# Hybrid decoder trunk with expert retrieval: raw tokens into the products, norms applied behind them, and the first heads routed one by one

**Trace summary.** One profiled execution on the slowest core, in us unless ns is written; L12 is line 12 of the kernel. 1 busy time (PEld: TensorE's weight loads), 2 busy tenths in 40 slices (PEclk: granted clock), 3 DMA queues, 4 the chain that ended last, 5 costly groups with the idle time before them and its releaser, 6 DMA issues.

```text
span 1701.0 us, 10790 instructions
## 1 busy us (share of the span) xinstructions
PE 1298.0 (76%) x3104; PEld 593.2 (35%) x3104; DVE 1114.0 (65%) x2502; ACT 318.0 (19%) x773; POOL 628.1 (37%) x530
## 2 busy tenths in 40 slices
PE   7988988686976576878797675788797767666666
PEld 3444434332432232433343232444343222222222
DVE  1114787655469996556548999566549998565665
ACT  0212132111111122122111212122121221111111
POOL 1001332332424443434333433444434445455442
PEclk9999999898987888989899787999898778888888
DMA  9925999999999999999999999999999999999996
GB/s 383 413 95 223 422 421 421 409 408 423 421 418 380 375 358 415 416 421 421 422 416 419 370 348 422 390 421 421 420 422 404 364 379 360 413 404 415 411 408 258
DMA packets 92635, 660.43 MB, mean 388 GB/s; under 512 B 10432, under 2 KB 10704, under 8 KB 14240
## 3 DMA queue, kind: packets, MB, share of 16 engines
q0 software_dynamic: 74576, 539.34, 78.3%
q1 hardware_dynamic: 18000, 120.40, 17.3%
HBM read 658.65 MB, written 1.05 MB: 388 GB/s over the span
## 4 chain that ended last, share of the span: by engine, by line
PE 37%; DMA 33%; DVE 21%; issue 6%; ACT 1%; POOL 1%; DVEq 0%; SPq 0%; POOLq 0%
DMA rows<-in_peer_uv,experts 32%; PE moe L658 20%; PE ring L406 14%; DVE rows L1146 7%; DVE x L1129 5%; DVE work L1019 1%; ACT diag L829 1%; POOL rows L372 1%; DMA w_ring<-in_hy_w_out 1%; DVE work L1092 1%; DVE work L1090 1%; DVE side_e L1095 1%; PE ring L399 1%; DVE top_i L1025 1%; DVE top_i L1017 1%
## 5 line engine op out<-in xcount | busy, mean ns | idle before, releaser
L658 PE MATMUL moe<-rows,diag 128*128 128x512 f32 x1536 | 837.1, 703 | 361.2 <-ACT diag L829 360.9
L372 POOL DMA_INDIRECT rows<-in_peer_uv,experts x512 | 620.0, 1211 | 1031.4 <-PE moe L658 515.0
L1146 DVE CUSTOM_DVE_ANT_0 rows<-rows,h 128x1024 f32<-128x1024 f32 x512 | 616.1, 1224 | 406.9 <-DMA rows<-in_peer_uv,experts 405.7
L658 PEld LDWEIGHTS moe<-rows,diag 128*128 128x128 f32 x1536 | 338.4, 227 | 835.3 <-ACT diag L829 415.8
L406 PE MATMUL ring<-w_ring,work 128*128 128x512 f32 x608 | 271.3, 600 | 4.5 <-DMA w_ring<-in_hy_w_out 3.0
L822 ACT ACTIVATE gelus<-dots 128x4 f32<-128x4 f32 x128 | 26.3, 205 | 1043.6 <-DVE dots L1146 1043.6
L406 PEld LDWEIGHTS ring<-w_ring,work 128*128 128x128 f32 x608 | 115.7, 193 | 146.6 <-issue 141.8
L1129 DVE SCALAR_TENSOR_TENSOR x<-rows,pick_w,x 128x1024 f32<-128x1024 f32 x128 | 164.1, 1282 | 0.0
L829 ACT ACTIVATE diag<-ident,pick_w 128x128 f32<-128x128 f32 x384 | 126.3, 391 | 141.6 <-DVE pick_w L1157 141.6
L670 ACT ACTIVATE work<-ring 128x512 f32<-128x512 f32 (+2 forms) x128 | 69.7, 579 | 135.9 <-PE ring L406 115.6
L406 PE MATMUL ring<-rows,work 128*128 128x512 f32 x160 | 71.2, 603 | 1.9 <-ACT work L670 1.2
(11 more groups left out here) (121 smaller groups left out, 587.0 us busy)
## 6 DMA issues: line engine op xcount, KB each, us to landing
w_ring<-in_peer_w_q SPq DMA_DIRECT2D x32, 1024.0 KB, 9.2
w_ring<-in_hy_w_in SPq DMA_DIRECT2D x24, 1024.0 KB, 13.6
rows<-in_hy_w_in SPq DMA_DIRECT2D x16, 1024.0 KB, 27.0
w_ring<-in_hy_w_out SPq DMA_DIRECT2D x12, 1024.0 KB, 15.5
rows<-in_peer_uv,experts POOLq DMA_INDIRECT x512, 9.7
w_ring<-in_mla_w_out SPq DMA_DIRECT2D x8, 1024.0 KB, 13.8
w_ring<-in_mla_w_down SPq DMA_DIRECT2D x8, 704.0 KB, 12.8
w_ring<-in_mla_w_q_up SPq DMA_DIRECT2D x6, 768.0 KB, 12.3
```

Of the source, the lines that this page charges most:

```text
L372: pool.indirect_dma_start(rows[:, slot, :], None, a["peer_uv"], bass.IndirectOffsetOnAxis(experts[:, u % 2, p:p + 1], 0)).then_inc(rows_la ...
L658: last = nc.tensor.matmul(moe[:, c * BANK:(c + 1) * BANK], diag[:, group % 2, k, :], rows[:, slot, D + c * BANK:D + (c + 1) * BANK], start ...
L1146: last = nc.vector.tensor_tensor_reduce(out=rows[:, slot, 0:D], in0=rows[:, slot, 0:D], in1=h[:, u % 2, :], scale=1.0, scalar=0.0, op0=ALU ...
```

**Timings so far.**

| what | value |
|---|---|
| time, median of 3 runs | 1701.87 us (1696.3 to 1707.16) |
| profiled execution, its own time | 1702.78 us |
| its span | 1701.0 us |
| busy: PE / DVE / ACT / POOL | 76% / 65% / 19% / 37% |
| indirect gathers of expert rows | 512, 539.34 MB, 78.3% of the 16 engines' span |
| all HBM reads | 658.65 MB |
| moved over the span | mean 388 GB/s |
| moved in 188 to 460 us | 418 GB/s |
| moved in 880 to 1030 us (around the end of unit 1) | 386 GB/s |

**Reference program.**

```python
def rmsnorm(x, g):
    y = xf * lax.rsqrt(jnp.mean(xf * xf, axis=-1, keepdims=True) + NORM_EPS)
    return (y * g.astype(jnp.float32)).astype(x.dtype)
...
def gmlp_retention_mixer(h, w_in, gm_v_norm, gm_w_s, gm_b_s, ret_norm, w_out):
    proj = h @ w_in
    a_u, a_v, r_q, r_k, r_v, r_g = jnp.split(proj, HY_SPLITS, axis=-1)
    y_a = chunk_gating_mlp(jax.nn.gelu(a_u, approximate=False), jax.nn.gelu(a_v, approximate=False),
                           gm_v_norm, gm_w_s, gm_b_s)
    q = rope(r_q.reshape(b, s, RET_HEADS, RET_QK_DIM))
    k = rope(r_k.reshape(b, s, RET_HEADS, RET_QK_DIM))
    y_b = retention(q, k, r_v.reshape(b, s, RET_HEADS, RET_V_DIM))
    y_b = rmsnorm(y_b, ret_norm.reshape(RET_HEADS, RET_V_DIM)).reshape(b, s, RET_V_WIDTH)
    y_b = jax.nn.silu(r_g) * y_b
    return jnp.concatenate([y_a, y_b], axis=-1) @ w_out
...
def peer(h, w_q, sub_keys, u_tab, v_tab):
    qry = (xt @ w_q).reshape(t, PEER_HEADS, 2, PEER_HALF)
    scores = jnp.einsum('thpd,pkd->thpk', qry, sub_keys).astype(jnp.float32)
    top_s, top_i = lax.top_k(scores, PEER_TOPK)
    cand = top_s[:, :, 0, :, None] + top_s[:, :, 1, None, :]
    best_s, best_c = lax.top_k(cand.reshape(t, PEER_HEADS, PEER_TOPK * PEER_TOPK), PEER_TOPK)
    i1 = jnp.take_along_axis(top_i[:, :, 0], best_c // PEER_TOPK, axis=-1)
    i2 = jnp.take_along_axis(top_i[:, :, 1], best_c % PEER_TOPK, axis=-1)
    experts = i1 * PEER_N_KEYS + i2
    gates = jax.nn.softmax(best_s, axis=-1).astype(h.dtype)
    act = jax.nn.gelu(jnp.einsum('td,thkd->thk', xb, u_tab[eb]), approximate=False)
    return jnp.einsum('thk,thkd->td', gb * act, v_tab[eb])
...
    for layer in range(DEPTH):            # layer 0: hybrid mixer, layer 1: latent attention (mla)
        h = rmsnorm(x, norm_mix[layer])
        x = x + (gmlp_retention_mixer(h, ...) if layer % 2 == 0 else mla(h, ...))
        h = rmsnorm(x, norm_ffn[layer])
        x = x + peer(h, peer_w_q[layer], peer_sub_keys[layer], peer_u[layer], peer_v[layer])
    return rmsnorm(x, final_norm)
```

**Change tried.**

- The projections of a unit take the transposed raw tokens, each row of the transpose scaled by the norm's gain on the way out of PSUM. The inverse root of the mean square is a scale at the evacuation of the product, a factor in the rotation, or (for the routing) a scale in the gates' exponential. `h` is still made before the experts' dot products.
- The gain of the retention norm is applied at the evacuation of the transposed `y`; the out-projection starts with the retention half, before the gMLP half is mixed.
- In unit 0 the routing goes in steps of one, one, two, two and two heads, with its first step right behind the first scores, and ahead of the queries of the others. The picks' row buffers 2 to 8 hold query weights at first, and each gather waits only for its own buffer.
- Unit 1's first products no longer run ahead of the first group of picks.
- TensorE takes 2, 3 or 4 of the four picks of a group, by unit and group; the vector engine takes the rest.

```diff
+ROUTE_AT = (18, 20)
+EARLY_STEPS = (2, 3, 2, 2)
+
+
+def steps_of(u):
+
+    pairs = [(h, h + 2) for h in range(0, PH, 2)]
+    return [(0, 1), (1, 2)] + pairs[1:] if u == 0 else pairs
+
+
+STEPS_BEFORE = [sum(len(steps_of(v)) for v in range(u)) for u in range(UNITS)]
+
+G_MIX, G_FFN = (0, 16), (8, 24)
+G_RET, G_LAT, G_ALL = 32, 40, 45
+
+
+def te_picks_of(u, g):
+
+
+    if u == 0:
+        return 4 if g >= 23 else 2 if 10 <= g < 18 or g < 10 and g % 2 else 3
+    if g >= 22 and u < LAYERS * BLOCKS - 1 or g < 7:
+        return 4
+    return 3
+
+
+TE_PICKS = [te_picks_of(u, g) for u in range(UNITS) for g in range(GROUPS)]
...
-            names += ["in0", "in1", "mix0", "mix1", "yT0", "yT1", "yT2", "yT3", "out0", "out1"]
+            names += ["in0", "in1", "yT2", "yT3", "out0", "mix0", "mix1", "out1", "yT0", "yT1"]
...
+        if u == 0:
+            names += ["fT0", "q0", "q1", "fT1", "qT0", "qT1", "sc0", "sc1",
+                      "q2", "qT2", "q3", "sc2", "qT3", "q4", "sc3", "qT4", "sc4"]
+        else:
+            names += ["fT0", "fT1", "q0", "qT0", "q1", "sc0", "qT1", "q2", "sc1", "qT2", "q3", "sc2", "qT3", "sc3"]
...
         n_first = 2 * len(IN_ORDER) + 8
-        buffer_of = [i % (ROWS + W_SLOTS) if i < n_first else ROWS + (i - n_first) % W_SLOTS for i in range(len(chunks))]
+        n_early = n_first + 8
+        buffer_of = [i % (ROWS + W_SLOTS) if i < n_first else i - n_first + 2 if i < n_early
+                     else ROWS + (i - n_early + 1) % W_SLOTS for i in range(len(chunks))]
+        last_in = [max(i for i in range(n_early) if buffer_of[i] == b) for b in range(ROWS)]
+
+        def wait_chunk_used(eng, i):
+            _, u, name = chunks[i]
+            if name in ("half0", "half1"):
+                eng.wait_ge(out_halves, 2 * u + int(name[4:]) + 1)
+            else:
+                wait_full(eng, u, name)
+
...
-            sp.dma_start(x[:, 0, :], a["x"][0:P, :]).then_inc(x_landed, 16)
-            sp.dma_start(gain_mix[:], a["norm_mix"][0:1, :].broadcast_to([P, D])).then_inc(gain_mix_landed, 16)
+            sp.dma_start(x[:, 0, :], a["x"][0:P, :]).then_inc(x_landed[0], 16)
+            sp.dma_start(gainsT[:], a["gainsT"]).then_inc(gains_landed, 16)
...
-            wait_full(pool, 0, "out1")
             for u in range(UNITS):
                 for p in range(PICKS):
-                    if p % QP == 0:
-                        pool.wait_ge(experts_set, u * QUARTERS + p // QP + 1)
+                    for i, (h0, _) in enumerate(steps_of(u)):
+                        if p == h0 * TOPK:
+                            pool.wait_ge(experts_set, STEPS_BEFORE[u] + i + 1)
...
                     if pick >= ROWS:
                         wait_picks_done(pool, pick - ROWS)
+                    else:
+                        wait_chunk_used(pool, last_in[slot])
...
-                pe.wait_ge(normed, 2 * u + 1)
-                for i in range(2):
-                    transposes(u, f"hT{i}", h[:, u % 2, i * 512:(i + 1) * 512], 4)
-                wait_evac(pe, u, "hT0", "hT1")
-                project(u, "in4", hT, KD)
+                wait_x(u)
+                for i in range(2):
+                    transpose_x(u, f"hT{i}", i)
+                bank = fill(u, "in4")
+                wait_evac(pe, u, "hT0")
+                project_part(bank, hT, 0, KD // 2, 0, KD - 1)
+                wait_evac(pe, u, "hT1")
+                project_part(bank, hT, KD // 2, KD, 0, KD - 1).then_inc(full_of(u, "in4"), 1)
...
-                yield 9
-
+                yield 12
                 pe.wait_ge(v_normed, u + 1)
+                for i in (2, 3):
+                    transposes(u, f"yT{i}", y[:, i * 512:(i + 1) * 512], 4)
+                out0 = fill(u, "out0")
+                wait_evac(pe, u, "yT2", "yT3")
+                project_part(out0, yT, KD, 2 * KD, KD, KD - 1).then_inc(out_halves, 1)
+                yield 13
                 pe.wait_ge(ws_masked, 1)
                 for i in range(2):
                     bank = fill(u, f"mix{i}")
@@ -480,25 +543,28 @@
                         last = nc.tensor.matmul(bank[:, j * GM_D:(j + 1) * GM_D], wsT[:, g, :],
                                                 gm_v[:, g * GM_D:(g + 1) * GM_D], start=True, stop=True)
                     last.then_inc(full_of(u, f"mix{i}"), 1)
-                yield 10
+                out1 = fill(u, "out1")
+                project_part(out1, yT, KD, 2 * KD, KD, KD - 1).then_inc(out_halves, 1)
+                yield 15
                 wait_evac(pe, u, "mix0", "mix1")
-                for i in range(4):
+                for i in (0, 1):
                     transposes(u, f"yT{i}", y[:, i * 512:(i + 1) * 512], 4)
-                for i in range(2):
-                    yield 11 + 2 * i
-                    wait_evac(pe, u, "yT0", "yT1", "yT2", "yT3")
-                    bank = fill(u, f"out{i}")
-                    project_part(bank, yT, 2 * KD, 0, KD)
-                    yield 12 + 2 * i
-                    project_part(bank, yT, 2 * KD, KD, 2 * KD).then_inc(full_of(u, f"out{i}"), 1)
+                wait_evac(pe, u, "yT0", "yT1")
+                project_part(out0, yT, 0, KD, KD, KD - 1).then_inc(full_of(u, "out0"), 1)
+                yield 16
+                project_part(out1, yT, 0, KD // 2, KD, KD - 1)
+                if u == 0:
+                    wait_evac(pe, u, "out0")
+                    transpose_x(u, "fT0", 0)
+                project_part(out1, yT, KD // 2, KD, KD, KD - 1).then_inc(full_of(u, "out1"), 1)
 
...
+                def head_queries(i, k0, k1, w):
+                    bank = fill(u, f"q{i}") if k0 == 0 else ring[:, PRODUCT[u, f"q{i}"] % RING, :]
+                    for k in range(k0, k1):
+                        last = nc.tensor.matmul(bank[:, 0:2 * P], hT[:, k * P:(k + 1) * P],
+                                                w[:, k % 4, i * 2 * P:(i + 1) * 2 * P],
+                                                start=k == 0, stop=k == KD - 1, skip_group_check=True)
+                    return last
+
                 if u == 0:
+
+                    yield at_group
+                    wait_evac(pe, u, "fT0")
+                    w = next_chunk()
+                    for i in range(2):
+                        head_queries(i, 0, KD // 2, w)
+                    wait_evac(pe, u, "out1")
+                    transpose_x(u, "fT1", 1)
+                    w = next_chunk()
+                    wait_evac(pe, u, "fT1")
+                    for i in range(2):
+                        head_queries(i, KD // 2, KD, w).then_inc(full_of(u, f"q{i}"), 1)
                     pe.wait_ge(late_landed, 16 * len(late))
-                pe.wait_ge(normed, 2 * u + 2)
-                for i in range(2):
-                    transposes(u, f"fT{i}", h[:, u % 2, i * 512:(i + 1) * 512], 4)
-                yield at_group + 1
-                wait_evac(pe, u, "fT0", "fT1")
-                queries(0)
-                yield at_group + 2
-                query_transposes(0)
-                queries(1)
-                yield at_group + 3
-                scores(0)
-                query_transposes(1)
-                queries(2)
-                yield at_group + 4
-                scores(1)
-                query_transposes(2)
-                queries(3)
-                yield at_group + 5
-                scores(2)
-                query_transposes(3)
-                yield at_group + 6
-                scores(3)
+                    for i in range(2):
+                        query_transposes(i)
+                    for i in range(2):
+                        scores(i)
+                    queries(2)
+                    query_transposes(2)
+                    queries(3)
+                    scores(2)
+                    query_transposes(3)
+                    queries(4)
+                    scores(3)
+                    query_transposes(4)
+                    scores(4)
...
+            def evacuate_normed(u, name, dst, func=None, width=BANK):
+
+                act.wait_ge(mix_rs_set, u + 1)
+                bank = wait_full(act, u, name)
+                scale = rs[:, u % 2, 0:1]
+                if func is None:
+                    last = nc.scalar.mul(dst, bank[:, 0:width], scale)
+                else:
+                    last = nc.scalar.activation(dst, bank[:, 0:width], func, scale=scale)
+                last.then_inc(evac_of(u, name), 1)
+
+            def scale_blocks(u, name, dst, gain, count):
+
+                bank = wait_full(act, u, name)
+                act.wait_ge(gains_landed, 16)
+                for j in range(count):
+                    last = nc.scalar.mul(dst[:, j * P:(j + 1) * P], bank[:, j * P:(j + 1) * P], gainsT[:, gain + j:gain + j + 1])
+                last.then_inc(evac_of(u, name), 1)
+
...
+            def take_exp(u, i):
+
+                h0, h1 = steps_of(u)[i]
+                act.wait_ge(h_set, u + 1)
+                act.wait_ge(logits_set, STEPS_BEFORE[u] + i + 1)
```

(168 more changed lines are left out.)

427 lines of the change are left out of this document (226 added, 201 removed).

**Forecast.** From about 163 us on, DMA at 418 GB/s was taken as the bound, with a serial chain before the first gather. 1702 us less 21 (head) and 22 (stages: 20 plus 2) gave 1659 us, range 1638 to 1685.

**Outcome.** The edit saved 2.8% of the run time.

| | before | after |
|---|---|---|
| time, median | 1700.76 us | 1654.87 us (1652.43 to 1657.03) |
| ratio, 95% interval | | 0.9719 (0.9685 to 0.9754) |
| span of the profiled execution | 1701.0 us | 1650.7 us |
| moved, mean | 660.43 MB, 388 GB/s | 658.57 MB, 399 GB/s |
| mean granted clock of TensorE | 0.878 | 0.913 |

The account below looks back on a forecast made before the run.

Parts of the forecast that it names:

- The head, as a whole: Work before the first gather: four savings summing to 24 us there, of which 21 us were expected at the end.
- No gain and no normed tokens before the first product, 4 us: Start of the kernel: the first products need neither gain nor normed tokens, so about 4 us go.
- Raw transposes between product halves and smaller waits in the mixer, 6 us: Ahead of the first query: the 4.03 us wait for the new tokens' norm shrinks, with smaller mixer waits, 6 us.
- The first scores no longer wait for the second query product, 6.87 us: Before the first gather: the first scores need not wait behind the second query product, saving 6.87 us.
- One head instead of two up to the first names, 7 us: From first scores to first expert names, some 16 us: one head instead of two halves nearly every instruction, 7 us.
- What the head loses comes off the end almost one for one: Before the first gather: whatever the serial chain it waits for loses comes off the end almost one for one.
- The 3 us that the prediction took off for buffers still holding query weights: First gathers: 21 of 24 us expected at the end, since first buffers come free only as remaining queries run.
- Half of what the dips at units' ends lose comes back, 20 us, by the fourth pick: Units' ends and around 950 us: moving the fourth pick to TensorE was expected to recover 20 of 43 us lost.
- The norms into the products leave the vector engine too: In the stages: norm work also leaves the vector engine, counted within the 20 us expected back, without its own size.
- The gain rows no longer loaded behind the first gather: In the stages: gain rows are no longer loaded, for 2 us.
- The way to the other side: Stages: TensorE becomes last to free row buffers, losing the head's gain, 1725 us; slower by over 1% had chance 0.03.

**Why the prediction was right, and which term was mis-sized.**

The prediction was a sum of two gains, 21 us from an earlier first gather and 22 us in the stages that follow, for 1659 us. The kernel took 1654.87 us, 46 us less than before.

**Main cause.** The DMA engines bound the kernel from the first gather to the end: between the units' ends they move 412 to 421 GB/s in both kernels, but for unit 0 of the kernel after with its groups of two (409). So the end moves by what they bring less than that, at the start and around the units' ends. Two things made up for it. The first gather went out at 140.7 us in place of 163.3, and with the same MB left to move the kernel was 24 us ahead at 177 us. The fourth pick of a group (one expert row for each token, added with its weight), moved from the vector engine to TensorE in the groups around the change of unit, gave 20 us: with three picks everywhere the changed kernel took 1675.2 us, and the new shares put alone into the old kernel took 15 us off it.

**The head, as a whole: right.** Predicted were 24 us at the first gather; it moved by 22.6 us. Its terms, from the timelines:

- "No gain and no normed tokens before the first product, 4 us": mis-sized, the step that missed. The first product started at 9.87 us instead of 12.47, 2.6 us earlier, and what follows the block of the first four products started at 39.85 us instead of 41.40, 1.6 us earlier. With the gain's load and the norm gone from the path, the raw transposes waited for the identity matrix until 6.67 us, and the first product another 1.22 us for its weights. Two loads that had been hidden behind the gain and the norm took their place. Another 1.05 us went inside the block: of its matmuls, seven lay in 9.8 to 15 us and took 984 ns each, against 593 ns in 16 to 20 us, and in the kernel before only three lay there, at 1105 ns.
- "Raw transposes between product halves and smaller waits in the mixer, 6 us": the first query product started at 120.06 us instead of 128.25, 8.2 us, of which 1.6 come from the start; 6.6 us. Nearly all of it lay right ahead of the queries, where 6.7 us of wait, transposes and evacuation became 0.6 us of transposes between product halves: the wait of 4.03 us for the new tokens' norm is gone. The waits inside the mixer hardly shrank, from 1.03 and 1.15 to 1.15 and 0.78 us.
- "The first scores no longer wait for the second query product, 6.87 us": from query product to scores it took 9.6 us instead of 16.7, so 7.1 us.
- "One head instead of two up to the first names, 7 us": from the scores' start to the names it took 10.6 us instead of 17.3, so 6.7 us. With two heads routed at once again, the first gather was 8.1 us later and the kernel took 1665.8 us, 11 us more; the interval of that difference also holds 8 us.

**"What the head loses comes off the end almost one for one": right.** With the very first gather held back by 11.0 us and nothing else changed, the kernel took 1667.9 us, 13 us more, the same within the intervals. The 3 us that the prediction took off for buffers still holding query weights are not seen as lost: the gathers waited once, 4.1 us, for such a buffer, and the kernel was 24 us ahead with 600 MB left. The early gathers are not idle fill: in 135 to 170 us the kernel moves 324 GB/s with them and 187 GB/s with the delay.

**"Half of what the dips at units' ends lose comes back, 20 us, by the fourth pick": the size was right, the place only in part.** With the fours at the units' ends set back to three, the kernel took 1667.2 us, so these are worth 12 us. The other 8 us, the rest of the 20, are put down to the first seven groups of units 1 to 3, of which the prediction said nothing; in them the vector engine still finishes the unit's own routing. They were not run alone, but unit 0's groups of two, the only other part, changed nothing when set back (1653.9 us). That moving the pick brings the rate back is shown by the runs. In 460 to 640 us, around the end of unit 0, the vector engine was busy 153 us before and 143 us after, gathers waited 39.8 us and 16.5 us for row buffers that it freed, and the rate went from 383 to 404 GB/s. That these waits are what held the rate down, as the prediction had it, fits but is argued: in 188 to 460 us of the kernel before the gathers waited 78.9 us for the vector engine at 418 GB/s.

**"The norms into the products leave the vector engine too": little gain of it is seen in the stages.** With three picks everywhere, all else of the change kept, the kernel's lead over the old one was 24 us at 600 MB left and 28 us at the end, and its window of 460 to 640 us moved 385 GB/s against 383. In 880 to 1030 us it moved 397 GB/s against 386, so the 4 us between may be the norms'; their share was not run by itself. The gain rows no longer loaded behind the first gather, 2 us in the prediction, were 0.85 MB, 2.0 us at 421 GB/s; counted by bytes left they are part of the 24 us. Nor was it run by itself that unit 1's first products no longer go ahead of the first picks.

**The way to the other side did not come, and the trace shows what held it off.** It was that TensorE, given 37 picks more at a granted clock of 0.81 to 0.84, would be the last to free the buffers; its 1725 us, 66 us over the forecast, does not follow from its terms, by which half of the 81 us of added matmuls would be some 40. In part TensorE did become the last: gathers waited 75.0 us for it in 460 to 640 us, against 62.3 before. But the clock did not stay. It was 0.84 in that stretch with TensorE busy 128 us, 0.92 with 142 us, and 0.84 again with three picks everywhere and 121 us. The shares alone, in the old kernel, brought it to 0.93. The granted clock has two levels, 1.2 and 2.4 GHz, so 0.84 and 0.92 are means of stretches at either. The Trainium skill, in "TensorE: Matmul & The Clock Gate", section "What's actually happening", has it that "the default state is throttled, and activity releases the throttle"; these four windows agree with that. So the added matmuls were cheaper than the prediction's 0.55 us: those of the picks went from 837 us for 1536 to 868 us for 1684, 30 us for 148 more, or 0.2 us each of busy time; with the shares alone in the old kernel they took 871 us.

What stays open: whether a delay of the head grows on its way to the end. Both delayed kernels were later by 2 to 3 us more than the delay, and both were behind by only the delay when a third of the bytes had been moved. Between 322 and 160 MB left the kernel held back by 11.0 us went from 10 to 16 us behind; with intervals of about 6 us to each side this can't be told from the spread of the runs.

**What to carry to other kernels.**

Where a stream of transfers bounds a kernel from some point on, count its lead by the bytes left at the same moment of two traces: it tells which stretch gave the time, which the share of busy engines and the total of the waits do not. Before the start of the stream price the chain piece by piece, and look for what stands just behind the wait that is removed: here the loads of the identity matrix and of the weights, and slower first matmuls. In the stream, work may be shared out between the engines group by group: give it to the one that is free in that stretch, and judge by the rate there.

**What the runs showed of the hardware.**

- Giving TensorE more work raised its granted clock, from 0.84 to 0.92 or 0.93 in one stretch and from 0.81 to 0.89 or 0.90 in another, so that 148 more matmul instructions cost only 30 us of busy time. A price per matmul taken from a stretch with gaps is too high for one that fills them.
- Gathers of 8 KB rows by 128 indices each, beside the streamed weights, move 421 to 422 GB/s over windows of 50 us on this one core. The Trainium skill, in "HBM Reference", section "Specifications (TRN2)", gives about 358 GB/s for a core and about 425 GB/s for one that streams alone; the trace agrees with the second figure.
- The eight transposes at the very start took 1.97 us, against 1.04 us for the eight at 39.85 us: the same work at about half the pace, with TensorE idle before the first. The profile gives the granted clock of 0 to 60 us as 1.00. But in the kernel before eight transposes at 125.57 us, after 4.03 us of idle TensorE, took 1.94 us too, and there the profile gives 0.50 for 125 to 128 us, the lower level. So the start looks like the lower level as well, which is argued from the equal times and not shown.
- An idle stretch of TensorE in a serial chain cost more than its own length: behind that wait of 4.03 us, at a granted clock of 0.50 in 125 to 128 us and 0.81 in 128 to 137 us, the transposes took 1.94 us in place of 1.04, and the first query product 8.64 us in place of the 7.03 us of the next one, 2.5 us more together.
